# Feed-forward blocks of an encoder step: the seven products of one token half in a row, instead of the two halves product by product

## The chip, the cores and the metric

The kernel runs on one core of a Trainium2 chip. A core has a matrix engine (PE in the profile, with its weight loads as PEld), a vector engine (DVE), a scalar engine (ACT), a general engine (POOL) and a queue for transfers (SP). Each works through its own instructions in order, and they wait for one another by semaphores. The metric is the device time of one execution in microseconds; lower is better. The kernel before took 1478.3 us, the median of three runs (1477.3 to 1478.55).

## The reference

One step of a streaming encoder layer over 1024 prompt tokens and 32 further tokens (1056 in all), model width 1024:

```python
h = x + concatenate([attn, sgu]) @ w_out
hn = rms_norm(h, g_ffn)
y = h + (silu(hn @ w_gate) * (hn @ w_up)) @ w_down      # w_gate, w_up: 1024 x 2816
```

The attention and gating ahead of it, and the last norm behind it, are not touched by the change.

## The kernel before, in words

The program is written out by hand, one list of instructions per engine, with semaphores between them. The feed-forward stage goes over the 2816 hidden columns in 22 blocks of 128, numbered `f` (`FT` = 22). For one block it needs the gate and the up product, each with 1024 rows of weights. It gets both with seven products in place of eight, on sums and differences of the four quarters of the tokens and the weights (a scheme like Strassen's). The products are called P1 to P7. All values are split in two 16-bit parts, so one product is 4 slices x 3 passes = 12 matmuls of 264 columns (line 1139).

The tokens lie in two halves, `s` = 0 and 1. Both halves need all seven products, with the same weights. `ORDER` is P1, P2, P6, P3, P7, P4, P5. Four PSUM banks belong to each half and block; P1, P6, P7 and P5 go one after the other into the same bank (role "a"), each adding to what is there, and between them ACT copies the intermediate sum out. That is `keep` (line 1562): after P1, P6 and P7. The next of these products waits for that copy (`kept` in `product`).

Around the products, for each half of each block:

- `gate_1` (DVE, line 1991) after P2 and the copy of P1; then `silu` (ACT, 1567).
- `e_part` (POOL, 821) after the copy of P7; `gate_2` (DVE, 1996) after P4 and `e_part`; then `silu` again.
- `hidden` (DVE, 2002, 2004, 2007, 2010) after P5.
- `act_high` (ACT, 1572, twice) after lines 2004 and 2010, and `act_low` (DVE, 2017, twice) after `act_high`.

The next block's weights are made beside this: `t_blocks` (POOL, lines 812, 813, 815, 817) forms three combinations, `w_high` (ACT, 1500) and `w_low` (DVE, 1919) make the 16-bit parts, four blocks of weights (2048 elements) in the first call and three (1536) in the second. `t_blocks(f + 2)` stands on POOL behind both `e_part`s of block f, and it waits for the second `w_low(f + 1)`, whose input it overwrites. PE starts a block when both `w_low`s for it are done.

Block 0 is written out apart: there the first half's seven products already stand ahead of the second's. Blocks 1 to 20 run in a loop of two blocks a turn, block 21 behind it; these call `hidden_block`, which the change touches on PE, ACT and DVE. POOL and SP have no part in it. After block 21 the down projection follows (line 1196), whose first weights are prepared in block 21 (`d_piece`, lines 1585 and 2023).

Of the kernel before, what the change touches and what calls it, by code (L numbers as in the profile page):

```python
# [90 lines left out]
ORDER = list(PRODUCTS)  # L91
# [4 lines left out]
def encoder_step(nc, a):  # L96

    ctx = ExitStack()
    with ctx:
# [129 lines left out]
        def bank16(b, shape=(8, P)):  # L229
            v = PS[:, b, :].bitcast(F16)  # L230
            return v.rearrange("p (a b) -> p a b", a=shape[0])
# [617 lines left out]
        def _(pe):  # L849
# [208 lines left out]
            for i in range(8):  # L1058
# [3 lines left out]
                for h in range(HEADS):  # L1062
                    last = pe.transpose(bank16(1 + 2 * (i % 2))[:, h, :],
                                        kchl[i % 2][:, h].rearrange("p r d -> p (r d)"), ident16[:])
# [61 lines left out]
            def product(f, x, s, name):  # L1126

                ab, wb, role = PRODUCTS[name]
                o = bank(BANKS[x][s][role])[:, 0:SC]
                if not isinstance(f, int) or f:  # L1130
                    freed = {"P1": gate2, "P2": gate1, "P3": up1, "P4": act2}
                    if name in freed:
                        pe.wait_ge(freed[name], f * 2 + (s - 1))
                kept = {"P6": p1_kept, "P7": u2_kept, "P5": u3_kept}
                if name in kept:
                    pe.wait_ge(kept[name], f * 2 + (s + 1))
                for k in range(4):
                    for i, (zw, za) in enumerate(((0, 0), (1, 0), (0, 1))):
                        last = pe.matmul(o, wsp[x][:, zw, wb, k * P:(k + 1) * P],  # L1139
                                         ablk[:, ab, za, k * HT + s * SC:k * HT + (s + 1) * SC],  # L1140
                                         start=(name not in kept and k == 0 and i == 0), stop=(k == 3 and i == 2),
                                         skip_group_check=True)
                last.then_inc(p_done[name], 1)

            def hidden_block(f, x):
                pe.wait_ge(w2_lo, f * 2 + 2)
                for name in ORDER:
                    for s in range(2):
                        product(f, x, s, name)

            pe.wait_ge(w2_lo, 2)
# [10 lines left out]
            with pe.Fori(0, FT // 2 - 1) as m:  # L1162
                hidden_block(m * 2 + 1, 1)
                hidden_block(m * 2 + 2, 0)
# [49 lines left out]
        def _(act):  # L1214
# [278 lines left out]
            def w_high(f, x, half):  # L1493

                act.wait_ge(t_made, f * 4 + (4 if half else 2))
                if half == 0 and (not isinstance(f, int) or f >= 2):
                    act.wait_ge(p_done["P5"], f * 2 - 2)
                if half == 0 and isinstance(f, int) and f == 1:
                    act.wait_ge(h_ready, NT)
                act.activation(wsp[x][:, 0, 4 * half:7 if half else 4, :], tb if half else raw[x], ACT.Copy,  # L1500
                               scale=WS).then_inc(w2_hi, 1)
# [53 lines left out]
            def keep(f, x, s, name):  # L1555

                done, buf, free, kept = {"P1": ("P1", X32, al1, p1_kept), "P6": ("P6", Y32, act1, u2_kept),
                                         "P7": ("P7", Z32, al2, u3_kept)}[name]
                act.wait_ge(p_done[done], f * 2 + (s + 1))
                if not isinstance(f, int) or f:  # L1560
                    act.wait_ge(free, f * 2 + (s - 1))
                act.activation(buf[s], bank(BANKS[x][s]["a"])[:, 0:SC], ACT.Copy).then_inc(kept, 1)  # L1562

            def silu(f, s, half):
                buf, have, done = ((X32, gate1, silu1), (Z32, gate2, silu2))[half]
                act.wait_ge(have, f * 2 + (s + 1))
                act.activation(buf[s], buf[s], ACT.Silu, scale=1 / WS).then_inc(done, 1)

            def act_high(f, s, half):
                buf, have, done = ((X32, act1, ah1), (Z32, act2, ah2))[half]  # L1570
                act.wait_ge(have, f * 2 + (s + 1))
                act.activation(actT[:, ds(f, 1), 0, half, s * SC:(s + 1) * SC].squeeze(1), buf[s],  # L1572
                               ACT.Copy).then_inc(done, 1)

            def d_piece(q):
                dc, i = divmod(q, 6)
                if q == 0:
                    act.wait_ge(w2_lo, 2 * FT)
                if q % 6 == 0 and dc:
                    act.wait_ge(p_done["P5"], 2 * FT)  # L1580
                    if dc >= 2:
                        act.wait_ge(d_mm, NT * (dc - 1))
                nf = min(4, FT - 4 * i)
                act.wait_ge(d_loaded[q % 3], 16 * (q // 3 + 1))
                act.activation(wdh[dc % 2][:, 4 * i:4 * i + nf, :],  # L1585
                               dstage[q % 3][:, 0:nf * 256].rearrange("p (f n) -> p f n", f=nf),
                               ACT.Copy, scale=WS).then_inc(d_hi, 1)

            def hidden_block(f, x, last=False):
                for s in range(2):  # L1590
                    keep(f, x, s, "P1")
                if last:
                    d_piece(0)
                else:
                    w_high(f + 1, 1 - x, 0)
                for s in range(2):
                    silu(f, s, 0)
                for s in range(2):
                    keep(f, x, s, "P6")
                if last:  # L1600
                    d_piece(1)
                    d_piece(2)
                else:
                    w_high(f + 1, 1 - x, 1)
                for s in range(2):
                    keep(f, x, s, "P7")
                if last:
                    d_piece(3)
                for s in range(2):
                    silu(f, s, 1)  # L1610
                if last:
                    d_piece(4)
                for s in range(2):
                    act_high(f, s, 1)
                    act_high(f, s, 0)

# [43 lines left out]
        def _(dve):  # L1660
# [65 lines left out]
            for t in SCORE_TILES[:-1]:  # L1726

                o = SC_OFF[t]
                last = dve.memset(scores[0:CHUNK, o + S_OF[t] - CHUNK:o + S_OF[t]], INADMISSIBLE)
# [186 lines left out]
            def w_low(f, x, half):  # L1916
                dve.wait_ge(w2_hi, f * 2 + (half + 1))
                b = slice(4 * half, 7 if half else 4)
                dve.scalar_tensor_tensor(out=wsp[x][:, 1, b, :], in0=tb if half else raw[x], scalar=WS,  # L1919
                                         in1=wsp[x][:, 0, b, :], op0=ALU.mult, op1=ALU.subtract).then_inc(w2_lo, 1)  # L1920
# [67 lines left out]
            def gate_1(f, x, s):  # L1988
                dve.wait_ge(p_done["P2"], f * 2 + (s + 1))
                dve.wait_ge(p1_kept, f * 2 + (s + 1))  # L1990
                dve.tensor_tensor(X32[s], bank(BANKS[x][s]["b"])[:, 0:SC], X32[s], ALU.add).then_inc(gate1, 1)

            def gate_2(f, x, s):
                dve.wait_ge(p_done["P4"], f * 2 + (s + 1))
                dve.wait_ge(e_made, f * 2 + (s + 1))
                dve.tensor_tensor(Z32[s], bank(BANKS[x][s]["d"])[:, 0:SC], Z32[s], ALU.add).then_inc(gate2, 1)  # L1996
# [22 lines left out]
            def d_piece(q):  # L2019
                dc, i = divmod(q, 6)  # L2020
                nf = min(4, FT - 4 * i)
                dve.wait_ge(d_hi, q + 1)
                dve.scalar_tensor_tensor(out=wdl[dc % 2][:, 4 * i:4 * i + nf, :],
                                         in0=dstage[q % 3][:, 0:nf * 256].rearrange("p (f n) -> p f n", f=nf),
                                         scalar=WS, in1=wdh[dc % 2][:, 4 * i:4 * i + nf, :], op0=ALU.mult,
                                         op1=ALU.subtract).then_inc(d_split, 1)

            def hidden_block(f, x, last=False):
                for s in range(2):
                    gate_1(f, x, s)  # L2030
                if last:
                    for q in range(4):
                        d_piece(q)
                else:
                    w_low(f + 1, 1 - x, 0)
                    w_low(f + 1, 1 - x, 1)
                for s in range(2):
                    gate_2(f, x, s)
                if last:
                    d_piece(4)  # L2040
                for s in range(2):
                    hidden(f, x, s)
                for s in range(2):
                    act_low(f, s, 1)
                    act_low(f, s, 0)

# [104 lines left out]
```

## Time and profile before

| | |
|---|---|
| median of three runs | 1478.3 us |
| the profiled execution's own time | 1476.31 us |
| its span in the trace | 1474.4 us |
| PE, DVE, ACT, POOL busy | 87%, 62%, 43%, 30% of the span |
| matmuls of line 1139 (the seven products) | 3696, 420.0 us |

How to read it: the profile gives the busy time of each engine, the span in 40 slices, the costliest lines with the idle time ahead of them and what ended it, and the trace behind it gives the same for any stretch, down to single instructions. A row of the timeline has its start, its length, the engine, the line, and in brackets the idle time of that engine before it and who ended it. Instructions of one engine overlap a little, so the step from start to start is shorter than the length.

### The profile page before, as it was taken

To read this page: it belongs to the slowest core of one execution; us is meant where nothing else is said; L and a number is where in the kernel's file an instruction comes from. 1 tells how busy PE (TensorE), PEld (TensorE's weight loads), DVE (VectorE), ACT (ScalarE), POOL (GpSimd) and SP (SyncE) were. 2 spreads that over 40 slices of the span, in tenths; PEclk is the share of its full clock that TensorE was granted. 3 is DMA by queue.
4 is the path that set the end of the run, shared out by engine and by line. 5 is a ranking of instruction groups with operands and counts; after the bars stand their busy time and mean duration, and the time that the engine had idled before them with its cause. 6 is when DMAs were issued, how large, how long until landed. Compare 5 with 4: busy or idle time off the path is not lost.

```text
span 1474.4 us, 29883 instructions
## 1 busy us (share of the span) xinstructions
PE 1288.4 (87%) x10636; PEld 925.0 (63%) x10636; DVE 911.0 (62%) x1691; ACT 638.5 (43%) x1253; POOL 436.5 (30%) x518
## 2 busy tenths in 40 slices
PE   5968788999995336788997999999999998999997
PEld 3443334544443225566444888888888887888887
DVE  4324679999999995898655655555555553222012
ACT  3546786544156314887333444444444442101011
POOL 4772336486297100000202333333333310000001
PEclk9988999999997558999999999999999999999999
DMA  5221000102112100100531222222222128121013
GB/s 192 87 62 32 15 27 19 58 36 92 62 29 63 37 1 15 44 31 24 155 123 37 59 57 57 57 57 57 57 57 57 28 79 210 44 79 37 0 30 90
DMA packets 81594, 86.67 MB, mean 59 GB/s; under 512 B 6768, under 2 KB 63120, under 8 KB 81520
## 3 DMA queue, kind: packets, MB, share of 16 engines
q1 hardware_dynamic: 76112, 75.07, 17.8%
q10 hardware_dynamic: 4848, 8.99, 1.6%
q0 software_dynamic: 560, 1.61, 0.4%
q8 instruction: 49, 0.80, 0.2%
q14 instruction: 25, 0.20, 0.0%
HBM read 72.34 MB, written 13.31 MB: 58 GB/s over the span
## 4 chain that ended last, share of the span: by engine, by line
PE 51%; DVE 6%; ACT 2%; issue 2%; DMA 1%; SPq 1%; POOL 0%; POOLq 0%; DVEq 0%; ACTq 0%
PE PS L1139 28%; PE PS L1196 14%; PE PS L1102 5%; DVE M L1858 2%; DVE M L1847 2%; DMA M<-in_w_down 1%; PE PS L1022 1%; PE PS L1052 1%; PE PS L999 1%; SPq L631 1%; PE PS L1183 1%; ACT M L1454 0%; PE PS L1116 0%; ACT M L1443 0%; DVE M L425 0%
## 5 line engine op out<-in xcount | busy, mean ns | idle before, releaser
L1139 PE MATMUL PS<-M 128*128 128x264 f16 x3696 | 420.0, 277 | 9.6 <-ACT M L1562 9.6
L1139 PEld LDWEIGHTS PS<-M 128*128 128x128 f16 x3696 | 363.2, 98 | 66.0 <-ACT M L1562 10.2
L873 PE MATMUL PS<-M 128*128 128x512 f16 (+1 forms) x1512 | 305.9, 363 | 3.9 <-DVE M L425 3.6
L1196 PE MATMUL PS<-M 128*128 128x256 f16 x2112 | 233.0, 274 | 6.2 <-DVE M L2080 6.2
L873 PEld LDWEIGHTS PS<-M 128*128 128x128 f16 (+1 forms) x1512 | 138.7, 103 | 154.1 <-issue 13.8
L1196 PEld LDWEIGHTS PS<-M 128*128 (+1 forms) x2112 | 207.1, 98 | 31.7 <-issue 7.1
L1750 DVE TENSOR_SCALAR_CACHE_REDUCE M<-M,small 128x384 f16<-128x384 f32 (+6 forms) x224 | 214.5, 987 | 0.4 <-DVE small L1762 0.3
L667 POOL TENSOR_TENSOR small<-small 128x1 f32<-128x1 f32 x27 | 5.5, 203 | 543.1 <-ACT M L1509 293.7
L821 POOL TENSOR_TENSOR M<-M 128x264 f32<-128x264 f32 x44 | 34.7, 789 | 282.6 <-ACT M L1562 282.6
L2080 DVE SCALAR_TENSOR_TENSOR M<-PS,M 128x256 f32 (+1 forms) x32 | 13.6, 424 | 164.6 <-PE PS L1196 164.5
L1919 DVE SCALAR_TENSOR_TENSOR M<-M 128x2048 f16<-128x2048 f32 (+1 forms) x44 | 88.9, 2024 | 36.2 <-ACT M L1500 36.2
L1562 ACT ACTIVATE M<-PS 128x264 f32<-128x264 f32 x132 | 51.2, 388 | 100.9 <-PE PS L1139 88.0
L999 PE MATMUL PS<-M 128*128 128x512 f16 (+3 forms) x240 | 57.5, 367 | 39.3 <-DVE small L1847 39.3
L1102 PE MATMUL PS<-M 128*128 128x512 f16 x384 | 84.2, 379 | 0.0
L1022 PE MATMUL PS<-ident,M 128*128 128x128 f32 x306 | 56.2, 296 | 26.9 <-DVE M L1858 19.7
L1500 ACT ACTIVATE M<-M 128x2048 f16<-128x2048 f32 (+1 forms) x44 | 74.2, 1689 | 0.1
L1585 ACT ACTIVATE M<-M 128x1024 f16<-128x1024 f32 (+1 forms) x24 | 22.7, 978 | 116.4 <-PE PS L1183 81.4
L1443 ACT ACTIVATE M<-M,small 128x128 f32<-128x128 f32 (+8 forms) x66 | 51.8, 784 | 48.6 <-DVE small L1847 48.6
L1996 DVE TENSOR_TENSOR M<-PS,M 128x264 f32<-128x264 f32 x44 | 18.9, 431 | 83.8 <-PE PS L1139 82.4
L1572 ACT ACTIVATE M<-M 128x264 f32 (+1 forms) x88 | 37.2, 423 | 69.8 <-DVE M L2004 36.2
L1102 PEld LDWEIGHTS PS<-M 128*128 128x128 f16 x384 | 37.5, 98 | 43.5
L1022 PEld LDWEIGHTS PS<-ident,M 128*128 128x128 f32 x306 | 35.4, 148 | 45.9 <-issue 27.3
(167 smaller groups left out, 1860.3 us busy)
## 6 DMA issues: line engine op xcount, KB each, us to landing
M<-in_w_in SPq DMA_DIRECT2D x24, 512.0 KB, 4.5
M<-in_w_gate SPq DMA_DIRECT2D x22, 512.0 KB, 4.0
M<-in_w_up SPq DMA_DIRECT2D x22, 512.0 KB, 5.2
M<-in_w_down SPq DMA_DIRECT2D x20, 512.0 KB, 4.0
M<-in_x_prompt SPq DMA_DIRECT2D x16, 512.0 KB, 4.8
M<-in_w_out SPq DMA_DIRECT2D x8, 512.0 KB, 3.8
h_scratch<-M ACTq DMA_DIRECT2D x8, 512.0 KB, 5.1
M<-h_scratch SPq DMA_DIRECT2D x16, 256.0 KB, 7.3
```

Source lines behind the costliest of these rows:

```text
L873: last = pe.matmul(bank(b)[:, 0:w], xnT[:, ds(t, 1), k, s, :].squeeze(1), wt[wbuf(c)][:, k * w:(k + 1) * w], start=(k == 0 and i == 0), st ...
L999: last = pe.matmul(PSf[:, l_bank(j) * 512 + c0:l_bank(j) * 512 + c0 + n], qT[:, t, s, hd, :], key[:, hd, c0:c0 + n], start=(s == 0 and hd ...
L1022: last = pe.transpose(bank(pt_bank(g))[:, i * P:(i + 1) * P], LP[j % 4][:, (b0 + i) * P:(b0 + i + 1) * P], ident[:])
L1102: last = pe.matmul(bank(2 * p + d), mixT[:, t, k, s, :], wt[d][:, k * 512:(k + 1) * 512], start=(k == 0 and i == 0), stop=(k == KT - 1 and ...
L1139: last = pe.matmul(o, wsp[x][:, zw, wb, k * P:(k + 1) * P], ablk[:, ab, za, k * HT + s * SC:k * HT + (s + 1) * SC], start=(name not in kep ...
L1196: last = pe.matmul(o[:, 0:256], cols[:, ds(m * SC + r * P, P)], wt[dc % 2][:, f, :], start=(f == 0 and i == 0), stop=(f == FT - 1 and i == 2))
L1443: act.activation(x, x, ACT.Exp, scale=-1.0, bias=nmx[:, j % 4:j % 4 + 1], accum_out=rs[:, j % 4:j % 4 + 1]).then_inc(exp_done, 1)
L1500: act.activation(wsp[x][:, 0, 4 * half:7 if half else 4, :], tb if half else raw[x], ACT.Copy, scale=WS).then_inc(w2_hi, 1)
L1562: act.activation(buf[s], bank(BANKS[x][s]["a"])[:, 0:SC], ACT.Copy).then_inc(kept, 1)
L1572: act.activation(actT[:, ds(f, 1), 0, half, s * SC:(s + 1) * SC].squeeze(1), buf[s], ACT.Copy).then_inc(done, 1)
L1750: dve.tensor_scalar(dump[x][:, 0:S], scores[:, o:o + S], kth[:, j:j + 1], None, ALU.is_ge, ALU.add, accum_out=cnt[:, j:j + 1]).then_inc(se ...
L1919: dve.scalar_tensor_tensor(out=wsp[x][:, 1, b, :], in0=tb if half else raw[x], scalar=WS, in1=wsp[x][:, 0, b, :], op0=ALU.mult, op1=ALU.su ...
```

## The change

In `hidden_block`, on each of the three engines, the loop over the two halves moves outward. PE issues the seven products of half 0 and then the seven of half 1. ACT and DVE do likewise with what belongs to a half. The two calls of `w_high` and `w_low`, which stood between steps of both halves, are shared out: the first goes with half 0, the second with half 1. In the last block the five `d_piece`s are shared out as well.

```diff
             def hidden_block(f, x):                      # PE
                 pe.wait_ge(w2_lo, f * 2 + 2)
-                for name in ORDER:
-                    for s in range(2):
+                for s in range(2):
+                    for name in ORDER:
                         product(f, x, s, name)
...
             def hidden_block(f, x, last=False):          # ACT
                 for s in range(2):
                     keep(f, x, s, "P1")
-                if last:
-                    d_piece(0)
-                else:
-                    w_high(f + 1, 1 - x, 0)
-                for s in range(2):
+                    if last:
+                        d_piece(2 * s)
+                    else:
+                        w_high(f + 1, 1 - x, s)
                     silu(f, s, 0)
-                for s in range(2):
                     keep(f, x, s, "P6")
-                if last:
-                    d_piece(1)
-                    d_piece(2)
-                else:
-                    w_high(f + 1, 1 - x, 1)
-                for s in range(2):
+                    if last:
+                        d_piece(2 * s + 1)
                     keep(f, x, s, "P7")
-                if last:
-                    d_piece(3)
-                for s in range(2):
                     silu(f, s, 1)
-                if last:
-                    d_piece(4)
-                for s in range(2):
+                    if last and s:
+                        d_piece(4)
                     act_high(f, s, 1)
                     act_high(f, s, 0)
...
             def hidden_block(f, x, last=False):          # DVE
                 for s in range(2):
                     gate_1(f, x, s)
-                if last:
-                    for q in range(4):
-                        d_piece(q)
-                else:
-                    w_low(f + 1, 1 - x, 0)
-                    w_low(f + 1, 1 - x, 1)
-                for s in range(2):
+                    if last:
+                        d_piece(2 * s)
+                        d_piece(2 * s + 1)
+                    else:
+                        w_low(f + 1, 1 - x, s)
                     gate_2(f, x, s)
-                if last:
-                    d_piece(4)
-                for s in range(2):
+                    if last and s:
+                        d_piece(4)
                     hidden(f, x, s)
-                for s in range(2):
                     act_low(f, s, 1)
                     act_low(f, s, 0)
```

What stands on ACT in one block of the loop (the second of a turn). L1562 is a copy of a sum out of PSUM, L1500 `w_high`, L1567 `silu`, L1572 `act_high`; the rows between are the sequencer's. Before:

```order
L1562 ACTIVATE M<-PS 128x264
L1500 ACTIVATE M<-M 128x2048
L1567 ACTIVATE M<-M 128x264 x2
L1562 ACTIVATE M<-PS 128x264 x2
L1500 ACTIVATE M<-M 128x1536
L1562 ACTIVATE M<-PS 128x264 x2
L1567 ACTIVATE M<-M 128x264 x2
L1572 ACTIVATE M<-M 128x264
```

And now, the first half of a block, up to the first copy of the second half:

```order
L1562 ACTIVATE M<-PS 128x264
L1500 ACTIVATE M<-M 128x2048
L1567 ACTIVATE M<-M 128x264
L1562 ACTIVATE M<-PS 128x264 x2
L1567 ACTIVATE M<-M 128x264
L1572 ACTIVATE M<-M 128x264
L1572 ACTIVATE M<-M 128x264
L1562 ACTIVATE M<-PS 128x264
```

The copy of P1 of a half used to stand ahead of `w_high` with the other half's copy beside it. Now it stands behind both `act_high`s of the half before it. The four L1572 that closed a block (one is shown) are now two at the end of each half.

On DVE, the end of a block before (L2002 to L2010 are `hidden`, L2017 `act_low`):

```order
L2002 TENSOR_TENSOR M<-PS,M 128x264
L2004 SCALAR_TENSOR_TENSOR M<-PS,M 128x264
L2007 TENSOR_TENSOR M<-PS,M 128x264
L2010 SCALAR_TENSOR_TENSOR M<-M 128x264
L2002 TENSOR_TENSOR M<-PS,M 128x264
L2004 SCALAR_TENSOR_TENSOR M<-PS,M 128x264
L2007 TENSOR_TENSOR M<-PS,M 128x264
L2010 SCALAR_TENSOR_TENSOR M<-M 128x264
```

And now one half's end and the next half's first steps (lines ten lower in this file: L1992 to L2000 are `hidden`, L2007 `act_low`, L1981 `gate_1`, L1909 `w_low`):

```order
L1992 TENSOR_TENSOR M<-PS,M 128x264
L1994 SCALAR_TENSOR_TENSOR M<-PS,M 128x264
L1997 TENSOR_TENSOR M<-PS,M 128x264
L2000 SCALAR_TENSOR_TENSOR M<-M 128x264
L2007 ISA
L2007 TENSOR_TENSOR M<-M 128x264
L2007 ISA
L2007 TENSOR_TENSOR M<-M 128x264
L1981 TENSOR_TENSOR M<-PS,M 128x264
L1907 ISA
L1909 SCALAR_TENSOR_TENSOR M<-M 128x2048
```

`hidden` of one half is no longer followed by `hidden` of the other, but by its own `act_low`s and by `gate_1` of the half whose products PE is at by then.

## Rows read from the trace of the kernel before

**Rows 1.** The page: busy times; granted clock of TensorE in 40 slices.
```profile
PE 1288.4 (87%) x10636; PEld 925.0 (63%) x10636; DVE 911.0 (62%) x1691; ACT 638.5 (43%) x1253; POOL 436.5 (30%) x518
...
PEclk9988999999997558999999999999999999999999
```
**Rows 2.** The stretch of blocks 1 to 20: busy times (count), clock, DMA share, GB/s.
```profile
825.00:1198.00 373.00, 373.00 (x3318) 324.43 (x3316) 217.46 (x349) 169.22 (x316) 125.72 (x118) 1.00 0.19 52
```
**Rows 3.** Timeline, the first matmul of the down projection.
```profile
1219.52 21.78 PE L1196 MATMUL PS<-M 128*128 128x256 f16 x198
```
**Rows 4.** Timeline of one block of the loop, from P7 on.
```profile
911.92 0.39 ACT L1562 ACTIVATE M<-PS 128x264 f32<-128x264 f32 x1 [0.96 <-PE PS L1139]
...
913.09 1.27 POOL L812 TENSOR_TENSOR M<-M 128x512 f32<-128x512 f32 x1
...
915.54 1.27 POOL L815 TENSOR_TENSOR M<-M 128x512 f32<-128x512 f32 x1
915.98 0.43 DVE L2002 TENSOR_TENSOR M<-PS,M 128x264 f32<-128x264 f32 x1 [0.92 <-PE PS L1139]
...
916.89 1.27 POOL L817 TENSOR_TENSOR M<-M 128x512 f32<-128x512 f32 x1
917.12 1.33 DVE L2010 SCALAR_TENSOR_TENSOR M<-M 128x264 f32<-128x264 f32 x1
...
918.57 0.42 ACT L1572 ACTIVATE M<-M 128x264 f32 x1 [1.26 <-DVE M L2010]
...
919.50 0.43 DVE L2010 SCALAR_TENSOR_TENSOR M<-M 128x264 f32<-128x264 f32 x1
```
**Rows 5.** The same timeline, the start of the next block.
```profile
920.06 0.42 ACT L1572 ACTIVATE M<-M 128x264 f32 x1 [0.38 <-DVE M L2010]
920.66 0.39 ACT L1562 ACTIVATE M<-PS 128x264 f32<-128x264 f32 x1 [0.17 <-DVE M L2017]
...
921.69 1.90 ACT L1500 ACTIVATE M<-M 128x2048 f16<-128x2048 f32 x1
923.49 0.72 ACT L1567 ACTIVATE M<-M 128x264 f32<-128x264 f32 x2
...
925.71 1.47 ACT L1500 ACTIVATE M<-M 128x1536 f16<-128x1536 f32 x1
927.22 1.76 DVE L1919 SCALAR_TENSOR_TENSOR M<-M 128x1536 f16<-128x1536 f32 x1 [1.30 <-ACT M L1500]
```
**Rows 6.** Timeline of block 0: from a copy of a sum to PE's next product.
```profile
809.72 0.37 ACT L1562 ACTIVATE M<-PS 128x264 f32<-128x264 f32 x1
...
810.14 60.12 PE L1139 MATMUL PS<-M 128*128 128x264 f16 x518 [2.07 <-ACT M L1562]
```
**Rows 7.** Timeline, the end of block 0 and the start of block 1.
```profile
823.97 0.63 DVE L2010 SCALAR_TENSOR_TENSOR M<-M 128x264 f32<-128x264 f32 x1
...
824.53 2.91 DVE L2017 TENSOR_TENSOR M<-M 128x264 f16<-128x264 f32 x2
824.63 0.42 ACT L1572 ACTIVATE M<-M 128x264 f16<-128x264 f32 x1 [0.58 <-DVE M L2010]
824.97 0.37 ACT L1562 ACTIVATE M<-PS 128x264 f32<-128x264 f32 x1
```
**Rows 8.** Two stretches with waits of PE, columns as in rows 2.
```profile
610.00:790.00 180.00, 163.94 (x1510) 100.85 (x1509) 133.72 (x240) 99.58 (x181) 11.88 (x20) 1.00 0.25 76
807.50:814.30 6.80, 4.73 (x29) 3.23 (x26) 4.12 (x7) 2.65 (x4) 2.30 (x1) 0.75 0.00 0
```
**Rows 9.** Waits of PE in 610 to 790 us: total, times, longest.
```profile
PE PS L1022 <- DVE M L1858: 8.4, 17, 1.3
PE PS L1019 <- DVE M L1858: 3.7, 4, 1.6
```

**Rows 10.** Groups of instructions in 825 to 1198 us: busy, mean ns | idle before.
```profile
L2010 DVE SCALAR_TENSOR_TENSOR M<-M 128x264 f32<-128x264 f32 x38 | 33.4, 880 | 1.3
```

## The prediction

> **What bounds the kernel now.** I read the page first. PE is busy for 87% of the span, and its granted clock is full in nearly all of the second half of the span [rows 1]. Then the stretch of blocks 1 to 20: in 373.00 us PE is busy for 373.00 us, at clock 1.00, while DVE has work for 217, ACT for 169 and POOL for 126 [rows 2]. So nothing waits there but the other engines, and one matmul goes out every 373.00 / 3318 = 0.1124 us. A product (12 matmuls) takes 1.35 us, a half (seven) 9.45, a block 18.90. There is nothing in blocks 1 to 20 that an order of the products could win back. It can only keep this or lose some of it.
>
> **The clock face of a block.** The down projection starts on PE at 1219.52 [rows 3], which is where the last block ends. Sixteen blocks earlier, at 1219.52 - 16 x 18.90 = 917.12, ends the block of rows 4; it began at 898.22. P7 of half 1, the tenth product, ends at 898.22 + 13.50 = 911.72, and ACT starts its copy at 911.92: 0.20 later [rows 4]. P5 of half 0, the thirteenth, ends at 915.77, and L2002 starts at 915.98: 0.21 [rows 4].
>
> **Where the change could cost: the slack of a copy.** P1, P6, P7 and P5 of one half share a bank, and each waits for the copy of the one before. Before, three other products lie between two of them (4.05 us). Now it is one (1.35 us): P2, then P3, then P4. A copy releases PE 810.14 - 809.72 = 0.42 us after it starts [rows 6]. So the copy of P1 must start by 2.70 - 0.42 = 2.28 us after P1 began, that is after P5 of the half before ended. I call that moment 0.
>
> **The chain to that copy.** On ACT it now stands behind both `act_high`s of the half before. From the timeline, counted from the end of P5: L2010 starts at 917.12 - 915.77 = 1.35 [rows 4]. When it runs freely it takes 0.43, and L1572 follows 920.06 - 919.50 = 0.56 us after its start [rows 4, 5]: 1.91. The copy follows one step of ACT behind. Where the trace has that pair, the step is 824.97 - 824.63 = 0.34 [rows 7]; in the loop the pair is 0.60 apart at most, with a wait of its own in it (920.06 to 920.66) [rows 5]. So the copy starts at 2.25 to 2.51 and PE may go on at 2.67 to 2.93, where P6 could start at 2.70. I take 0.40 for the step, since the loop's form has register instructions ahead of the copy: a stall of 0.03, between 0 and 0.23. That is the second half of a block, 21 times (blocks 1 to 21), and the first half of block 21: 22 x 0.03 = 0.7 us, at most 5.1.
>
> **The first half of a block is different.** POOL's `t_blocks(f + 2)` still follows `e_part` of half 1. L812, L815 and L817 start 1.17, 3.62 and 4.97 us after the copy of P7 of half 1 starts (913.09, 915.54, 916.89 against 911.92), and run 1.27 us each [rows 4]. Before, half 1's P7 was followed by 5.40 us of products. Now it is P4 and P5 alone, 2.70 us. Counted from the end of the block (copy at -2.50), L815 runs from 1.12 to 2.39 and L817 from 2.47. So L2010 of half 1, due at 1.35, meets L815.
>
> What that costs is in the trace, as the same happened to half 0's L2010 before: it started 0.23 us behind L817 and took 1.33 us in place of 0.43; L1572 came only at 918.57, which is 1.45 after L2010's start in place of 0.56 [rows 4]. Lines that read PSUM are not hit: L2002 took 0.43 beside L815 [rows 4]. Before, this was free, since the next thing that PE needed of ACT was far away. Now the copy of P1 stands directly behind it. L1572 at 1.35 + 1.45 = 2.80, the copy at 3.14 to 3.40 (0.40 taken: 3.20), PE on at 3.62, in place of 2.70: a stall of 0.92, between 0.86 and 1.12.
>
> The Trainium skill has a rule for this (SBUF — State Buffer, "Who interferes with whom"): a VectorE instruction with two inputs in SBUF contends with a GpSimd one that reads SBUF, one with a single SBUF input does not, and the one that comes second waits out the first. The trace agrees, with 1.33 against 0.43 us for L2010 and 0.43 for L2002. By its word on who comes first, L815 at 1.12 wins against 1.35.
>
> How often: `t_blocks(f + 2)` exists in the loop behind blocks 1 to 19, so 19 block starts. Behind block 0, whose code is unchanged, L2010 took 0.63 and the copy started at 824.97 [rows 7]; block 1 began at 1219.52 - 21 x 18.90 = 822.62, so PE may go on at 825.39, against 825.32: 0.07. Behind block 20 there is no `t_blocks`.
>
> **What the delay drags along.** Both `act_low`s (two SBUF inputs) come behind L2010, and the first meets L817. In rows 7 two of them took 2.91 us. So `gate_1`, due at 2.90, starts at about 4.6. Its reader `silu` stands behind `w_high`, which begins 0.3 after the copy at 3.5 and lasts to about 5.3 (921.69 to the next start at 923.49: 1.80 [rows 5]), so `gate_1` is in time. `silu` at 5.3, the copy of P6 at 5.65. P6, started at 3.62, ends at 4.97, and P3 keeps PE until 6.32; P7 is free at 5.65 + 0.42 = 6.07. No second stall. The copy of P7 follows its product by 0.2, and `e_part`, `gate_2` and `silu` run beside P4 and P5 as now.
>
> **Other edits, at nothing.** The second `w_low` moves from the middle of a block into half 1. Its `w_high` starts at 9.45 + 2.5, `w_low` 1.51 later for 1.76 us [rows 5], so it ends at about 15.3: 3.6 us before the next block needs it, and 2.3 before `t_blocks`, which starts 1.33 before the block's end (-2.50 + 1.17). Only if that cover went would PE wait at the block's start. SP's loads of raw weights wait for it too; they then have more than a block before `t_blocks` reads them. The banks freed for P1 to P4 of the next block are freed by the same half half a block earlier, so those waits get looser. In block 21 the first `d_piece` on ACT may wait for its load while the copy of P6 is queued behind it; 0 to 0.5 us, once. Behind block 21 the down projection goes on with what was ready before.
>
> **Sum.** 19 x 0.92 = 17.5; 0.07; 22 x 0.03 = 0.7; block 21 0.2. Together 18.5 us. Against the profiled execution: 1476.3 + 18.5 = 1494.8. The median of the runs is 2.0 above it (1478.3), so 1496.8. With the bounds, 19 x 0.86 = 16.3 and 19 x 1.12 + 5.1 + 0.6 = 27.0: 1494.6 to 1505.3.
>
> **Rivals.**
>
> *The collision doesn't happen* (not slower). The margin between L815 and L2010 is 0.23 us. If POOL came later by that much, or DVE earlier, L2010 would go first and the copy would start at 2.25 to 2.51 in all halves. For it: it is the thinnest number here. Against it: before, L2010 came 0.23 behind L817 in the same way, and its mean over 19 blocks of two is 0.880 us, the middle of 0.43 and 1.33, so it lost each time [rows 4, 10]. Time: 1478.3 + 0 to 41 x 0.03, thus 1478 to 1480. It decides for no change when the step behind L1572 is under 0.37.
>
> *A faster kernel* would need less than 0.1124 us a matmul. The weights of a product are now reused seven products later rather than at once, and every matmul loads its own anyway. I see no mechanism; below 1475.3 only through noise.
>
> *Both halves stall clearly.* If ACT's step in the loop is 0.60, or PE needs more than 0.42 in the loop's form (rows 6 are from block 0), each of 41 halves loses a further 0.2 to 0.4: 1497 + 41 x 0.3 = 1509. For it: L1572 follows its releaser by 0.56 in the loop, so registers do cost something there. Against: that is in front of L1572, not behind it.
>
> *The clock falls.* PE was at 0.75 of full clock in 807.5 to 814.3, behind waits of some 2 us [rows 6, 8]. If each of the 19 stalls were followed by a stretch like that one, 25% of 6.8 us or 1.7 us each, it would be 1497 + 32 = 1529. Against it: in 610 to 790 us PE waited 21 times, up to 1.6 us, and the clock stayed at 1.00 [rows 8, 9]. The Trainium skill (TensorE: Matmul & The Clock Gate, "A second HAM failure mode: psum-queue depth-cycling") tells of a kernel whose short idles between groups of matmuls made the clock swing. By that rule it would be this rival's 1529; rows 8 speak against it here.
>
> *The change doesn't do what it says:* PE's order is written by hand, so this can't be, except that `w_low` came late for the block; with 3.6 us of cover I give it nothing.
>
> **Numbers.** The forecast (a collision at 19 block starts) 0.68; no collision 0.12; both halves 0.12; clock 0.04; unseen gain 0.04. Predicted 1497. Low end 1487: it leaves out the no-collision case and takes in a collision at half of the cost. High end 1508 takes in the bounds and most of the case of both halves. A measurement of this kernel can tell about 0.2% (3 us). Slower by more than that: 0.68 + 0.12 + 0.04 + a part of the no-collision case = 0.85; within it 0.11; faster 0.04.
>
> **What would show it.** In the profile after, line 1139 should have idle time of 17 to 19 us, all released by ACT's line 1562 (the page before has 9.6, all in block 0), so about 27 in all. In the timeline of a block, L2000 (the old L2010) of half 1 should take 1.3 us beside POOL's L815, the L1572 behind it should start 1.45 us after it, and PE should pause some 0.9 us before P6 of half 0, but not before P6 of half 1. The period should be 19.8 to 19.9 us. If PE pauses before P7 or P5, the part on what is dragged along is wrong; if the period is 18.9, the collision is; if both halves pause alike, the step of ACT was taken too small.

## The result, and the profile after

The changed kernel takes 1496.7 us (median of four runs, 1495.3 to 1501.5), the kernel before 1478.4 (four runs). The ratio is 1.0131, with a 95% interval of 1.0107 to 1.0155. That is 18.3 us slower; 1497 was forecast. Timed again beside the experiments below, it gave 1496.3 us and the same 1.0131 [1.0114, 1.0148].

The profiled execution is the longest of the four (1501.49 us, span 1499.6). Part of its surplus lies ahead of the stage that the change touches, so I compare the stage itself: from the first matmul of the seven products to the first of the down projection. Two rows of the timeline of the kernel after, PE only:

```profile
794.54 2.64 PE L1139 MATMUL PS<-M 128*128 128x264 f16 x22
...
1243.76 8.46 PE L1196 MATMUL PS<-M 128*128 128x256 f16 x76
```

The stage took 449.22 us. Before, it ran from 789.36 to the row of [rows 3], 430.16 us. The change costs 19.06 us there. Of this 0.15 lies in block 0, whose code is the same; blocks 1 to 21 alone (the last 3528 matmuls of the line, up to the first of the down projection) took 415.80 us in place of 396.90. That is 18.90 us, and the forecast's sum was 18.5.

The page after, its busy times and clock (they answer to [rows 1]), and its group of the seven products, with the idle time before it:

```profile
PE 1296.1 (86%) x10636; PEld 925.4 (62%) x10636; DVE 934.0 (62%) x1691; ACT 634.4 (42%) x1253; POOL 437.5 (29%) x518
...
PEclk9988999999996568999998999999999999999999
...
L1139 PE MATMUL PS<-M 128*128 128x264 f16 x3696 | 423.7, 277 | 24.9 <-ACT M L1562 24.9
```

A stretch from P7 of block 1 to the end of block 20 after, columns as in [rows 2], and who PE waited for in it (total, times, longest):

```profile
833.00:1225.00 392.00, 376.67 (x3320) 321.89 (x3318) 240.76 (x354) 164.18 (x316) 124.97 (x116) 1.00 0.18 48
```

```profile
PE PS L1139 <- ACT M L1562: 15.3, 20, 0.9
```

The clock is 1.00 throughout, as in [rows 2]. PE, which was busy all the time, now has 15.3 us without work, 20 times, and each time it is ACT's copy (L1562) that ends the wait: 19 times at the start of a block, 2 to 20, and once inside block 1, at 833.93. Idle of the line is 24.9 us in all, against 9.6 before.

Now one block boundary of the timeline after, which answers to [rows 4] (L1992 to L2000 are the old L2002 to L2010, L2007 is `act_low`, L1981 `gate_1`):

```profile
904.46 0.39 ACT L1562 ACTIVATE M<-PS 128x264 f32<-128x264 f32 x1 [2.31 <-PE PS L1139]
...
907.16 0.43 DVE L1992 TENSOR_TENSOR M<-PS,M 128x264 f32<-128x264 f32 x1 [0.92 <-PE PS L1139]
...
908.09 1.26 POOL L815 TENSOR_TENSOR M<-M 128x512 f32<-128x512 f32 x1
908.30 1.34 DVE L2000 SCALAR_TENSOR_TENSOR M<-M 128x264 f32<-128x264 f32 x1
909.43 1.33 POOL L817 TENSOR_TENSOR M<-M 128x512 f32<-128x512 f32 x1
909.57 1.83 DVE L2007 TENSOR_TENSOR M<-M 128x264 f32 x2
909.77 0.42 ACT L1572 ACTIVATE M<-M 128x264 f32 x1 [1.29 <-DVE M L2000]
910.28 0.39 ACT L1562 ACTIVATE M<-PS 128x264 f32<-128x264 f32 x1
...
910.73 19.07 PE L1139 MATMUL PS<-M 128*128 128x264 f16 x168 [0.91 <-ACT M L1562]
911.32 0.42 DVE L1981 TENSOR_TENSOR M<-PS,M 128x264 f32<-128x264 f32 x1
```

Read it from the top. The block's last product ended 0.21 before L1992, at 906.95. L815 starts at 1.14 after that, L2000 at 1.35, and L2000 takes 1.34 us. L1572 starts 1.47 after it, the copy at 3.33, and PE goes on at 3.78, where it could have at 2.70. The bracket shows 0.91, since it counts from the modelled end of the matmul before; from start to start, less one matmul, the pause is 1.07. All pauses below are counted that second way.

The next boundary, and the middle of the block after it, where no POOL instruction runs:

```profile
930.09 0.37 ACT L1562 ACTIVATE M<-PS 128x264 f32<-128x264 f32 x1
...
930.51 19.07 PE L1139 MATMUL PS<-M 128*128 128x264 f16 x168 [0.71 <-ACT M L1562]
...
938.62 0.43 DVE L2000 SCALAR_TENSOR_TENSOR M<-M 128x264 f32<-128x264 f32 x1
...
939.18 0.42 ACT L1572 ACTIVATE M<-M 128x264 f32 x1 [0.37 <-DVE M L2000]
939.51 0.37 ACT L1562 ACTIVATE M<-PS 128x264 f32<-128x264 f32 x1
```

Here L2000 takes 0.43, the copy follows 0.33 behind L1572, and the 168 matmuls of the row at 930.51 run through the middle of the block without a pause. The period of a block is 930.51 - 910.73 = 19.78 us, and the one after is 19.96 (PE's next start is 950.47). Forecast was 19.8 to 19.9.

### The profile page after: what moved, and what is told of

Same layout as the page of the kernel before. It is cut to its first block, busy times and chain, and to the rows that moved or that the text cites. A ratio compares the mean times of both kernels' runs of the same rounds, so it can differ in the third digit from the quotient of the medians.

```text
span 1499.6 us, 29883 instructions
## 1 busy us (share of the span) xinstructions
PE 1296.1 (86%) x10636; PEld 925.4 (62%) x10636; DVE 934.0 (62%) x1691; ACT 634.4 (42%) x1253; POOL 437.5 (29%) x518
## 4 chain that ended last, share of the span: by engine, by line
PE 48%; DVE 8%; ACT 2%; issue 2%; DMA 1%; SPq 1%; ACTq 0%; POOLq 0%; DVEq 0%; POOL 0%
PE PS L1139 24%; PE PS L1196 14%; PE PS L1102 6%; DVE M L2000 2%; DVE M L1848 2%; DVE M L1837 2%; DMA M<-in_w_down 1%; PE PS L1022 1%; PE PS L1052 1%; PE PS L999 1%; SPq L631 1%; ACT M L1562 1%; DVE M L1997 1%; DVE M L1992 1%; PE PS L1183 1%
## 5 line engine op out<-in xcount | busy, mean ns | idle before, releaser
L1139 PE MATMUL PS<-M 128*128 128x264 f16 x3696 | 423.7, 277 | 24.9 <-ACT M L1562 24.9
L1139 PEld LDWEIGHTS PS<-M 128*128 128x128 f16 x3696 | 360.4, 98 | 87.9 <-ACT M L1562 31.4
L1909 DVE SCALAR_TENSOR_TENSOR M<-M 128x2048 f16<-128x2048 f32 (+1 forms) x44 | 88.9, 2024 | 26.7 <-ACT M L1500 26.7
L1562 ACT ACTIVATE M<-PS 128x264 f32<-128x264 f32 x132 | 50.6, 383 | 88.9 <-PE PS L1139 88.2
L1572 ACT ACTIVATE M<-M 128x264 f32 (+1 forms) x88 | 37.2, 423 | 93.0 <-DVE M L1994 59.2
L1500 ACT ACTIVATE M<-M 128x2048 f16<-128x2048 f32 (+1 forms) x44 | 74.2, 1688 | 0.0
L1848 DVE TENSOR_TENSOR M<-PS,M 128x512 f16<-128x512 f32 (+3 forms) x102 | 53.5, 548 | 19.0 <-ACT M L1454 18.5
L1567 ACT ACTIVATE M<-M 128x264 f32<-128x264 f32 x88 | 36.7, 418 | 66.3 <-DVE M L1986 64.8
```

Of the source, the lines that this page charges most:

```text
L1139: last = pe.matmul(o, wsp[x][:, zw, wb, k * P:(k + 1) * P], ablk[:, ab, za, k * HT + s * SC:k * HT + (s + 1) * SC], start=(name not in kep ...
L1848: dve.tensor_tensor(r[:, 1, 0:x * P], bank(pt_bank(g))[:, 0:x * P], r[:, 0, 0:x * P], ALU.subtract).then_inc(pt_ready, 1)
```

## The experiments

The theory is the prediction's: L2000 of half 1 is held by POOL's L815, and since the copy of P1 now stands right behind it on ACT, PE is held too. The rivals: ACT's order of work by itself, something at the block start (a branch, the new weights), or the clock.

The stage time of each profiled run, measured as above, stands beside the medians, since the runs scatter by a few us (the kernel before gave 1472.9 to 1479.3 in 13 runs) and the stage does not. The last column is the part of it that lies in blocks 1 to 21. Each ratio is to the kernel before as timed beside that run.

| kernel | median, us | ratio to before | stage, us | blocks 1 to 21, us |
|---|---|---|---|---|
| before | 1477 to 1478 | 1 | 430.16 | 396.90 |
| changed | 1496.7 | 1.0131 [1.0107, 1.0155] | 449.22 | 415.80 |
| e0, changed, again | 1496.3 | 1.0131 [1.0114, 1.0148] | 449.42 | 415.86 |
| e1, L815 and L817 late | 1479.7 | 1.0021 [1.0011, 1.0032] | 431.89 | 398.57 |
| e2, copy first | 1487.0 | 1.0068 [1.0049, 1.0087] | 438.73 | 404.99 |
| e3, both halves hit | 1510.4 | 1.0229 [1.0212, 1.0246] | 462.28 | 428.95 |
| e4, POOL 0.3 us later | 1485.3 | 1.0054 [1.0037, 1.0072] | 437.92 | 404.91 |
| e5, before, `t_blocks(1)` late | 1474.1 | 0.9978 [0.9965, 0.9990] | 426.08 | 396.90 |
| e6, all three edits | 1473.0 | 0.9973 [0.9960, 0.9986] | 425.96 | 397.11 |
| e7, before, L815 and L817 late | 1477.4 | 0.9997 [0.9982, 1.0012] | 429.98 | 396.90 |

**e0: the changed kernel again.**

> The changed kernel again, to stand beside the others on the same chip. Collision theory (L2000 of half 1 held by POOL's L815 at 19 block starts, which holds the copy of P1 and so PE): 1495 to 1498 us, idle of line 1139 about 25 us, 10 us of it in block 0. The two-stall theory (both halves stall by ACT's queue order as such) expects the same time, but PE pauses also in the middle of blocks.

As expected, and the pauses lie at the same places as in the first trace, once a block before P6 of half 0, none in the middle (but for one in block 1, before P7; more on it below). That speaks against ACT's order alone.

**e1: take the collision away.**

```diff
                 pool.tensor_tensor(raw[x][:, 2], ...)                  # L813
+                if not isinstance(f, int):
+                    pool.wait_ge(al1, f * 2 - 2)
                 pool.wait_ge(t_made, f * 4 + 1)
                 pool.tensor_tensor(tb[:, 1], ...)                      # L815
```

> The changed kernel, but POOL's third and fourth instruction of t_blocks (L815, L817) wait until both act_lows of the block before are through, so no POOL instruction stands beside L2000 of half 1. Collision theory: L2000 takes 0.43 us in every half, PE pauses 0.1 to 0.2 us at the first block of a loop turn only (ACT's step of 0.51 us there), the time falls by 16 to 18 us to 1479 to 1481. If ACT's queue order alone costs the time (two act_highs ahead of the copy, whatever POOL does), it stays above 1492. If a fall of TensorE's clock is behind it, nothing changes.

The time falls by 16.7 us to 1479.7, in the expected range. L2000 (here L2002) runs freely, and a pause is left at every other block start. Timeline of e1 at such a boundary (L1574 is `act_high`, L1564 the copy), and the group of L2002 in 825 to 1198 us, to be read against [rows 10]:

```profile
897.86 0.43 DVE L2002 SCALAR_TENSOR_TENSOR M<-M 128x264 f32<-128x264 f32 x1
...
898.42 0.42 ACT L1574 ACTIVATE M<-M 128x264 f32 x1 [0.39 <-DVE M L2002]
898.94 0.39 ACT L1564 ACTIVATE M<-PS 128x264 f32<-128x264 f32 x1
```

```profile
L2002 DVE SCALAR_TENSOR_TENSOR M<-M 128x264 f32<-128x264 f32 x39 | 16.9, 432 | 1.3
```

The copy comes 0.52 behind L1574 here and 0.33 at the next boundary. The two alternate, as the loop has two blocks a turn. PE pauses 0.16 to 0.18 us at the slow ones, nine times, 1.5 us in all: that is most of e1's remainder over the old order (398.57 - 396.90 = 1.67 in blocks 1 to 21). The edit frees the two `act_low`s behind L2000 as well, so e1 shows what the collision costs, and not through which of the held instructions. It doesn't take every meeting away either. POOL's last instruction of the four (here L819) now comes later and meets `w_low` (L1911, two operands in SBUF, 2.29 us). Group of L819 in 825 to 1198 us:

```profile
L819 POOL TENSOR_TENSOR M<-M 128x512 f32<-128x512 f32 x20 | 46.7, 2337 | 1.6
```

At the next boundary it starts 0.02 us behind L1911 and takes 3.40 us in place of 1.27. Now POOL is the one that is held, and PE doesn't wait for it here.

**e7: the same edit in the kernel before.** Run last, to ask whether the old order paid for its collision too.

> The kernel before with the same edit as in the run with POOL's third and fourth instruction late: L815 and L817 wait for both act_lows of the block before. Collision theory: L2010 of half 0 takes 0.43 us in place of 1.33, and the time doesn't change (1476 to 1479 us, PE without a pause in blocks 1 to 21), since in the old order nothing that PE needs soon stands behind L2010. If the collision cost PE something before as well, the time falls by more than 3 us.

```profile
L2012 DVE SCALAR_TENSOR_TENSOR M<-M 128x264 f32<-128x264 f32 x39 | 17.1, 439 | 1.3
L1141 PE MATMUL PS<-M 128*128 128x264 f16 x3318 | 373.4, 276 | 0.0
```

These are two groups of e7 in 825 to 1198 us. The old L2010 falls from a mean of 880 ns [rows 10] to 439, and nothing changes (0.9997 [0.9982, 1.0012]). So the change did not bring a collision; it moved one to where it costs.

**e2: take away what stands behind the collision.** The collision stays, but the copy goes ahead of the second `act_high` of the half before. Its old place is deleted, and block 0 hands the first copy over in the same way.

```diff
                     act_high(f, s, 1)
+                    if s == 0:
+                        keep(f, x, 1, "P1")
+                    elif not last:
+                        keep(f + 1, 1 - x, 0, "P1")
                     act_high(f, s, 0)
```

> The changed kernel, but on ACT the copy of P1 stands between the two act_highs of the half before, ahead of the one that waits for L2000. POOL still collides with L2000 (1.33 us). The copy can start at 1.55 us after P1 began, in place of 2.2 or 3.2. Theory (the collision costs only since the copy stands behind it): no pause of PE before P6, 1478 to 1480 us, with L2000 at half 1 still 1.33 us long. But gate_1 stays late by the collision, and w_high comes ahead of silu by the same step; if that second path mattered, PE would pause before P7 and the time would stay above 1485.

Half right. The pause before P6 is gone, but the time stays at 1487.0, 7 us above what I expected of the theory. Timeline of e2 at a boundary (L2004 is `hidden`'s last, L2011 `act_low`, L1985 `gate_1`):

```profile
901.91 1.34 DVE L2004 SCALAR_TENSOR_TENSOR M<-M 128x264 f32<-128x264 f32 x1
902.19 0.39 ACT L1562 ACTIVATE M<-PS 128x264 f32<-128x264 f32 x1
...
903.38 0.42 ACT L1572 ACTIVATE M<-M 128x264 f32 x1 [0.80 <-DVE M L2004]
903.91 1.91 ACT L1500 ACTIVATE M<-M 128x2048 f16<-128x2048 f32 x1
904.94 0.42 DVE L1985 TENSOR_TENSOR M<-PS,M 128x264 f32<-128x264 f32 x1
905.73 0.41 ACT L1567 ACTIVATE M<-M 128x264 f32<-128x264 f32 x1
...
906.04 0.37 ACT L1562 ACTIVATE M<-PS 128x264 f32<-128x264 f32 x1
...
906.46 15.81 PE L1139 MATMUL PS<-M 128*128 128x264 f16 x139 [0.33 <-ACT M L1562]
```

The copy of P1 (902.19) is early. But the second `act_high` still waits for the held L2004, and behind it stand `w_high` (1.9 us), `silu` and the copy of P6 (906.04). The last product of the block before ended at 900.56; P7 was due 5.40 later, at 905.96, and starts at 906.46, 0.50 late. At every other boundary it is 0.28. So the held instruction has a second path to PE, through the copy of P6. In the changed kernel it is hidden, since PE has by then already stood still for 0.9 us.

**e4: move POOL by 0.3 us.** A 128x64 instruction ahead of L812.

```diff
+                if not isinstance(f, int):
+                    pool.tensor_tensor(cmask[:, 0:64], cmask[:, 64:128], cmask[:, 128:192], ALU.add)
                 pool.tensor_tensor(tb[:, 0], ...)                      # L812
```

> The changed kernel with one small POOL instruction (128x64, about 0.3 us) ahead of t_blocks in the loop, so that the four come 0.3 us later and L2000 meets the last tenth of L813 in place of nearly all of L815. Collision theory: L2000 takes about 0.6 us, PE pauses before P6 by at most 0.3; but both act_lows are then held by L815 and L817, gate_1 is later, and PE pauses about 0.5 us before P7, as in block 1 of the changed kernel. Sum 19 x 0.5 to 0.7: 1487 to 1492 us. If the margin of 0.23 us between L815 and L2000 were without effect, 1496 us; if only the pause before P6 counts, 1480 to 1483.

Faster than I said: 1485.3. Timeline of e4 at a boundary (L2002 is the old L2010, L2009 `act_low`, L1983 `gate_1`; L815 and L817 are the second and third of `t_blocks` here, L819 the last):

```profile
840.71 1.28 POOL L815 TENSOR_TENSOR M<-M 128x512 f32<-128x512 f32 x1
...
841.89 0.43 DVE L2002 SCALAR_TENSOR_TENSOR M<-M 128x264 f32<-128x264 f32 x1
841.95 1.50 POOL L817 TENSOR_TENSOR M<-M 128x512 f32<-128x512 f32 x1
842.24 2.93 DVE L2009 TENSOR_TENSOR M<-M 128x264 f32 x2
...
845.09 0.42 DVE L1983 TENSOR_TENSOR M<-PS,M 128x264 f32<-128x264 f32 x1
845.54 0.42 ACT L1569 ACTIVATE M<-M 128x264 f32<-128x264 f32 x1 [0.59 <-DVE M L1983]
845.87 0.37 ACT L1564 ACTIVATE M<-PS 128x264 f32<-128x264 f32 x1
846.30 16.09 PEld L1141 LDWEIGHTS PS<-M 128*128 128x128 f16 x144 [0.48 <-ACT M L1564]
```

L2002 slips in between two POOL instructions and is not held at all, where I had put it at 0.6 us. The two `act_low`s behind it are (2.93 us), so `gate_1` is late, and with it `silu`, the copy of P6 and P7. That is the path I had expected; the pause before P7 is 0.35 and 0.17 in turn, not 0.5, with 0.18 before P6 ahead of the shorter one. The third of a microsecond on POOL is worth 11 us of the 18. Which of DVE's instructions meets which of POOL's decides the price.

**e3: hit the other half as well.** Two spare POOL instructions in each block of the loop (the even ones are shown), released by a DVE instruction that stands two ahead of L2000 of half 0.

```diff
                 e_part(m * 2, 0)
+                spare(m * 2)      # wait act2 of half 0; twice 128x512, ident and ident -> cmask
                 e_part(m * 2, 1)
```

> The changed kernel with two spare POOL instructions of t_blocks' size (128x512, inputs in SBUF, output to a table no longer used), released by the instruction ahead of L2000 of half 0, so that half 0's L2000 is held as half 1's is. Collision theory: the second half of each of blocks 1 to 20 pauses by 0.8 to 0.9 us too, 20 x 0.85 = 17 us more, 1512 to 1516 us. If the pause at the block start has another cause (branch, weights, semaphores of a new block), the time stays at 1495 to 1500.

```profile
914.92 2.23 POOL L827 TENSOR_TENSOR cmask<-ident 128x512 f16<-128x512 f32 x2 [2.42 <-DVE M L2010]
915.14 1.11 DVE L2016 SCALAR_TENSOR_TENSOR M<-M 128x264 f32<-128x264 f32 x1
...
917.13 9.62 PE L1155 MATMUL PS<-M 128*128 128x264 f16 x84 [0.48 <-ACT M L1578]
```

In this middle of a block (L2016 is the old L2010) the held instruction takes 1.11 us and PE pauses 0.64 before P6 of half 1, in each of 20 blocks: 12.8 us, against 462.28 - 449.42 = 12.9 in the stage. Nothing starts anew there, neither a turn of the loop nor a set of weights. I expected 0.85 each. The spare instruction held DVE 0.22 us less than L815 does (1.11 against 1.33), and the pause is less by the same. PE loses the excess of the held instruction almost one for one.

**e5 and e6: the collision ahead of block 1.** Before block 1, `t_blocks(1)` runs beside four DVE sums that stand on the way to the stage's longest wait (7.5 us of the 9.6). In the changed kernel's trace, as in that of before:

```profile
797.14 1.26 POOL L812 TENSOR_TENSOR M<-M 128x512 f32<-128x512 f32 x1
797.28 1.40 DVE L1942 TENSOR_TENSOR M<-M 128x256 f32<-128x256 f32 x1 [2.18 <-ACT M L1525]
798.36 1.44 POOL L813 TENSOR_TENSOR M<-M 128x512 f32<-128x512 f32 x1
798.60 1.48 DVE L1943 TENSOR_TENSOR M<-M 128x256 f32<-128x256 f32 x1
```

```diff
+            pool.wait_ge(hn_lo, NT - 1)
             t_blocks(1, 1, 0)
             e_part(0, 0)
```

> The kernel before, where only t_blocks(1) on POOL, ahead of the first e_part, waits until the sums of the eighth token tile are through (hn_lo 8). In the kernel before it runs beside L1952 to L1957 at 792 us, which take 1.40 us each in place of 0.35, ahead of the longest wait of the stage (7.5 us). Collision theory: 4 x 1.05 = 4.2 us off that wait, 1474 to 1475 us, 1473 to 1476 with what it may meet later. If that wait has another end (a transfer, the norm), no change.

> The changed kernel with all three: the copy of P1 ahead of the last act_high, L815 and L817 late, and t_blocks(1) late. It shows whether the new order can reach the old one's pace: 22 blocks at 18.90 us and the 4 us of block 0. Expected 1474 to 1476 us, the same as the kernel before with t_blocks(1) late within 0.1%; PE without a pause in blocks 1 to 21. If half-by-half order has a cost of its own on PE, it stays above that by more than 3 us.

In e5 (the old order) the sums go at their free pace, and the wait shrinks:

```profile
796.49 0.43 DVE L1953 TENSOR_TENSOR M<-M 128x256 f32<-128x256 f32 x1 [2.19 <-ACT M L1526]
796.83 0.42 DVE L1954 TENSOR_TENSOR M<-M 128x256 f32<-128x256 f32 x1
...
800.11 4.54 PE L1140 MATMUL PS<-M 128*128 128x264 f16 x24 [3.50 <-ACT M L1563]
```

The wait is 3.50 in place of 7.5, the stage 430.16 - 426.08 = 4.1 us shorter, the kernel 3.1 us faster by the medians of the same chip (0.9978 [0.9965, 0.9990]). e6, the new order with all three edits, has a stage of 425.96 us and 1473.0 us (0.9973 [0.9960, 0.9986]), 1 us below the range. Its group of the products in 825 to 1198 us has no idle time:

```profile
L1142 PE MATMUL PS<-M 128*128 128x264 f16 x3318 | 373.4, 276 | 0.0
```

Blocks 1 to 21 take 397.11 us, 0.2 above e5 and the kernel before, and the one pause there is of 0.20, in block 21: the copy of P6 stands behind a `d_piece` that waited 1.57 us for its load. So with the collisions out of the way and the copy of P1 one place earlier, both orders run at PE's pace: the new order has next to no cost of its own there, and no gain. The comparison of the two orders rests on these blocks and not on the whole stages, as block 0 went differently in e5 and e6: PE waited longer in e6 (7.1 us of idle time in the stage against 5.7), but its granted clock was 1.00 in 800 to 815 us, against 0.77 in e5. Why the clock differed was not looked into. The intervals of e5 and e6 overlap, and neither is shown to be the better.

## Why the prediction was right

**PE-bound, nothing to win.** Right: 18.90 us a block before, and e6 reaches the same pace in the new order (397.11 us for 21 blocks) but does not beat it (396.90).

**The chain to the copy.** Right in each link: L2000 at 1.35, taking 1.34 us (1.33 foreseen), L1572 1.47 behind its start (1.45), the copy at 3.33 and 3.16 in turn (3.20).

**The step behind L1572.** I took 0.40 between 0.34 and 0.60. It is 0.33 and 0.51 in turn, a mean of 0.42. The pause is 0.86 and 1.06, a mean of 0.95 against 0.92. Pauses before P6 come to 18.2 us, against 17.5.

**The second halves.** 0.7 us was put down for 22 of them. There is none: the step there is 0.33, so the copy starts at 2.25 and PE may go on at 2.67, 0.03 ahead of its time. The bound of 5.1 us was not needed. Nor is there anything of the 0.2 us that were put down for block 21, which took 18.90 us as before.

**What the delay drags along.** Right for blocks 2 to 20, but missed in block 1. There L2000 took only 0.64 us, and both `act_low`s were held behind it (2.92 us), so `gate_1` came at 832.72, `silu` at 833.17 and the copy of P6 at 833.50. PE paused 0.48 before P7. I had read this very collision in [rows 7], but followed it only as far as P6. The pause before P6 of block 1 was 0.08, against 0.07.

**How near the sum was.** The terms were less exact than their total: 0.6 us too little for the pauses before P6 and nothing for the 0.48 of block 1, against 0.9 us put down for pauses that are not there. That these nearly cancel, 18.5 against 18.90, is luck. The 17.5 us that carry the sum are not.

**Where the reasoning had a gap.** The prediction gave the second path, through the copy of P6, a slack of 0.25 us (P7 free at 6.07, due at 6.32). In the block above it is 0.33 (the copy at 912.68, P7 due at 913.43). But that slack is there only since the first pause has moved everything on PE back by 0.92; by the same numbers P7 would be due at 5.40 without it, 0.67 before it is free. The prediction didn't say so. It bears on the low end, where the first pause is small. In what I expected of e2 I named the path and took it to be free. e2 and e4 show P7 0.2 to 0.5 late without the first pause.

**The clock.** It stayed at 1.00, with 20 waits of up to 0.9 us in that stretch. The rival of 1529 us falls. The Trainium skill's case of short idles that make the clock swing (TensorE: Matmul & The Clock Gate, "A second HAM failure mode: psum-queue depth-cycling") does not show here.

**The port rule.** The Trainium skill says (SBUF — State Buffer, "Who interferes with whom") that the order of issue decides who blocks. The runs agree: with L815 0.21 us ahead of L2000 DVE lost 0.9 us; with L2002 0.06 ahead of the next POOL instruction, in e4, that one took 1.50 in place of 1.27.

**The other rivals.** No collision (1478 to 1480 us) is what e1 gives once the collision is really taken away, 1479.7. Both halves pausing by ACT's step alone is refuted by the middle of the blocks, which has no pause; e3 makes both halves pause (1510.4) only by a second collision.

Idle of line 1139 was to be about 27 us and is 24.9. The trace counts each of the 20 pauses 0.16 us short; with that it is 28.1.

## What to carry to other kernels

A busy bound engine is kept busy by slack, and an order of work that looks equal can spend it: here three products stood between two uses of a bank and now one, so a delay of 0.9 us that had been free reached PE 19 times. When work is moved, follow the other engines' queues to what now stands directly behind an instruction that is sometimes held, and go on past the first consumer, as a first pause may hide a second. And look for DVE and POOL side by side on operands in SBUF: in the changed kernel two such places cost 17 us and 4 us, the second of them in the kernel before as well, and each went away by letting POOL wait for work that it did not need. The first was moved rather than removed: it became a hold of POOL, 1.1 us a block on average in e1, which this kernel can afford.

## What the runs showed of the hardware

- The copy at the start of a loop turn follows ACT's instruction ahead of it by 0.51 to 0.52 us, the one in the middle of a turn by 0.33, in the boundaries read here and in e1's; PE's pauses alternate to match (0.86 and 1.06) through all the turns. That the loop's jump is the cause was not tested.
- When DVE and POOL issue long rows of such instructions at once they take turns: L1942 and L1943 took 1.40 and 1.48 us, L812 and L813 1.26 and 1.44. Apart, in e5, the same steps of DVE took 0.43 and 0.42; POOL's take 1.27 where no DVE instruction with two operands in SBUF runs beside them ([rows 4]).
- TensorE's granted clock stayed at 1.00 over 392 us with 20 pauses of 0.5 to 1.1 us in them, one about every 20 us.
- Executions of one kernel differ by some 6 us here (1472.9 to 1479.3 in one set of the kernel before, 1474.4 to 1481.5 in another). In the traces the stage's first matmul came at 787.31 to 794.54 us, behind the same work. The stage itself repeats within 0.2 us (449.22 and 449.42), and blocks 1 to 21 within 0.1 (415.80 and 415.86; 396.90 in each of before, e5 and e7). Why the part ahead of it varies was not looked into.
